# Mixture-of-experts layer: each TensorE width body counts its own items and tests the next, and weights are loaded only for items in use

**Trace summary.** One profiled execution on the slowest core, in us unless ns is written; L12 is line 12 of the kernel. 1 busy time (PEld: TensorE's weight loads), 2 busy tenths in 40 slices (PEclk: granted clock), 3 DMA queues, 4 the chain that ended last, 5 costly groups with the idle time before them and its releaser, 6 DMA issues. The chain is left out here.

```text
span 2684.1 us, 43018 instructions
## 1 busy us (share of the span) xinstructions
PE 2470.5 (92%) x15846; PEld 2063.6 (77%) x15847; DVE 869.1 (32%) x2112; ACT 540.3 (20%) x1064; POOL 352.1 (13%) x398
## 2 busy tenths in 40 slices
PE   8978998994999889999999999999999999999697
PEld 4534665553767789989889899999999999999443
DVE  3335665443212112222223223222222322222264
ACT  4323554221010111111111111111111111111344
POOL 2000300122010110010111111111111112111011
PEclk9999999995999999999999999999999999999899
DMA  5000102004343456667778788889899999989540
GB/s 181 0 8 3 67 1 81 32 24 133 118 146 125 164 178 195 220 204 233 242 238 267 234 259 275 256 279 295 280 290 284 291 287 287 291 288 292 214 149 39
DMA packets 451244, 499.93 MB, mean 186 GB/s; under 512 B 31657, under 2 KB 433081, under 8 KB 450097
## 3 DMA queue, kind: packets, MB, share of 16 engines
q1 hardware_dynamic: 419680, 464.48, 53.5%
q0 software_dynamic: 31472, 34.15, 4.0%
HBM read 507.76 MB, written 59.08 MB: 211 GB/s over the span
## 5 line engine op out<-in xcount | busy, mean ns | idle before, releaser
L1474 PE MATMUL ps<-rowsT,raw 128*128 128x128 f32 (+6 forms) x8192 | 1099.7, 297 | 79.5 <-issue 79.5
L1474 PEld LDWEIGHTS ps<-rowsT,raw 128*128 128x128 f32 x8192 | 1051.0, 193 | 128.1 <-issue 88.6
L1474 PE MATMUL ps<-act_f,raw 128*128 128x128 f32 (+6 forms) x4096 | 583.0, 297 | 0.0
L1474 PEld LDWEIGHTS ps<-act_f,raw 128*128 128x128 f32 x4096 | 528.4, 191 | 23.6 <-issue 2.3
L1368 POOL DMA_INDIRECT y_choices<-y_out,idx_now x96 | 95.9, 999 | 1274.5 <-ACT y_out L1389 1222.2
L1420 DVE TENSOR_SCALAR yT<-ps,bias_now 128x128 f32<-128x128 f32 (+2 forms) x256 | 100.1, 392 | 478.3 <-PE ps L1474 477.6
L1405 ACT ACTIVATE sig<-gate 128x256 f32<-128x256 f32 (+2 forms) x128 | 61.7, 482 | 920.7 <-DVE gate L1443 920.7
L1449 DVE TENSOR_SCALAR up<-ps,bias_now 128x128 f32<-128x128 f32 (+2 forms) x256 | 100.3, 392 | 437.1 <-PE ps L1474 437.1
L1443 DVE TENSOR_SCALAR gate<-ps,bias_now 128x128 f32<-128x128 f32 (+2 forms) x256 | 100.3, 392 | 372.5 <-PE ps L1474 368.8
L1380 ACT ACTIVATE rowsT<-ps 128x128 f32<-128x128 f32 (+2 forms) x264 | 80.5, 313 | 681.1 <-PE ps L1484 680.0
L511 PE MATMUL ps<-ring,work 128*128 128x512 f32 (+1 forms) x384 | 159.2, 572 | 1.7 <-DVE ring L393 1.7
(11 more groups left out here) (271 smaller groups left out, 1664.2 us busy)
## 6 DMA issues: line engine op xcount, KB each, us to landing
raw<-in_w_gate_up SPq DMA_DIRECT2D x262, 1024.0 KB, 5.3
raw<-in_w_down SPq DMA_DIRECT2D x128, 1024.0 KB, 5.6
choices<-y_choices SPq DMA_DIRECT2D x8, 2048.0 KB, 8.1
xa<-in_x SPq DMA_DIRECT2D x16, 512.0 KB, 10.2
ring<-in_w_in SPq DMA_DIRECT2D x4, 1440.0 KB, 16.1
ring<-in_w_out SPq DMA_DIRECT2D x2, 2048.0 KB, 11.2
h_rows<-ring SPq DMA_DIRECT2D x8, 512.0 KB, 2.6
late_weights<-in_w_ple_gate SPq DMA_DIRECT2D x8, 512.0 KB, 6.0
```

The costliest lines, as they stand in the source:

```text
L1474: last = nc.tensor.matmul(bank[:, 0:n], raw[u % RAW][:, k, c * P:(c + 1) * P], x[:, k, 0:n], start=(k == 0), stop=(k == KD - 1))
```

**Old kernel.**

| what | value |
| --- | --- |
| time, median of 3 runs | 2696.62 us (2685.61 to 2702.41) |
| the profiled execution | 2686.11 us, span 2684.1 us |
| TensorE busy | 2470.5 us, 92% of the span |
| DMA in the second half of the expert stage (1800 to 2400 us) | 285 to 291 GB/s, busy share 0.90 to 0.92 |
| loads of 1 MB of weights | 262 of w_gate_up, 128 of w_down |

**Reference program.**

```python
def expert_block(args):               # one expert's tokens; w_gate_up is 1024 x 2048, w_down 1024 x 1024
    e, xb = args
    gu = xb @ w_gate_up[e] + b_gate_up[e]
    g, u = jnp.split(gu, 2, axis=-1)
    g = jnp.minimum(g, SWIGLU_LIMIT)
    u = jnp.clip(u, -SWIGLU_LIMIT, SWIGLU_LIMIT)
    act = (u + 1.0) * (g * jax.nn.sigmoid(SWIGLU_ALPHA * g))
    return act @ w_down[e] + b_down[e]
...
y = jax.ops.segment_sum(y_rows * row_w[:, None].astype(y_rows.dtype), row_tok, num_segments=N)
```

**Patch.** The loop and its shared end are gone from TensorE's program. Each body adds 1 to a register that holds the item's number, tests the next item's class against its own width and against the narrower ones, and jumps straight to the body that fits, or, with none, past all of them. SyncE asks for the next item's first six units only if that item's class is above 0, and its closing waits count one load less for each buffer.

```diff
--- before.py
+++ after.py
@@ -1166,34 +1166,27 @@
             last.then_inc(sorted_psum, 1)
-def width_tests(nc, eng, cls):
-    ahead = []
+def width_tests(nc, eng, cls, widest, at):
+    for w in range(widest, 0, -1):
+        eng.br_eq(cls, w, on_true=f"width_{w}", on_false=f"{at}_not_{w}")
+        nc.switch_bb(f"{at}_not_{w}")
+    eng.br("widths_passed")
+def width_bodies(nc, eng, cls, item):
     here = nc.cur_bb
-    eng.br_eq(cls, 0, on_true="width_end", on_false="width_is_not_0")
-    ahead.append(nc.switch_bb("width_is_not_0", parent=here))
-    for w in range(1, len(WIDTHS)):
-        eng.br_eq(cls, w, on_true=f"width_{w}", on_false=f"width_is_not_{w}")
-        ahead.append(nc.switch_bb(f"width_is_not_{w}", parent=ahead[-1]))
-    eng.br(f"width_{len(WIDTHS)}")
-    nc.switch_bb("width_end", parent=here)
-    return ahead
-def width_bodies(nc, eng, ahead, exit_ahead):
-    eng.br("widths_passed").branch_hint(exit_ahead)
+    width_tests(nc, eng, cls, len(WIDTHS), "first")
     eng.addr_align(256)
-    here = nc.cur_bb
     for w in range(len(WIDTHS), 0, -1):
-        with nc.body(f"width_{w}", parent=ahead[w - 1], valid_engines=[eng.engine]):
-            yield WIDTHS[w - 1]
-            eng.br("width_end")
+        with nc.body(f"width_{w}", parent=here, valid_engines=[eng.engine]):
+            yield WIDTHS[w - 1], eng.snap(item, min_val=0, max_val=MAX_ITEMS - 1)
+            eng.reg_add(item, item, 1)
+            width_tests(nc, eng, cls, w, f"after_{w}")
             eng.addr_align(256)
     nc.switch_bb("widths_passed", parent=here)
@@ -1300,28 +1293,36 @@
                     sp.wait_ge(rows_gathered, 16 * CH)
                 load_unit(u, first)
-            def load_item(i):
+            def load_ahead(i, after):
+                for u in range(RAW):
+                    unit_used(sp, i, N_UNITS - RAW + u)
+                    load_unit(u, after)
+            def load_item(i, last_may_come):
                 this = sp.value_load(m.items[0:1, bass.ds(i, 1)], min_val=0, max_val=E - 1)
                 after = sp.value_load(m.items[0:1, bass.ds(i + 1, 1)], min_val=0, max_val=E - 1)
-                for u in range(RAW, N_UNITS + RAW):
+                for u in range(RAW, N_UNITS):
                     unit_used(sp, i, u - RAW)
-                    load_unit(u % N_UNITS, this if u < N_UNITS else after)
+                    load_unit(u, this)
+                if last_may_come:
+                    with sp.If(class_of(sp, i + 1) > 0):
+                        load_ahead(i, after)
+                else:
+                    load_ahead(i, after)
             with sp.Fori(0, KD) as i:
-                load_item(i)
+                load_item(i, False)
                 sp.dma_start(late.w_gate[:, bass.ds(i, 1), :], w_ple_gate.rearrange(
                     "l (k p) n -> p (l k) n", p=P)[:, bass.ds(i, 1), :]).then_inc(late.loaded, 16)
                 sp.dma_start(late.p_sb[:, bass.ds(i, 1), :], p.rearrange(
                     "l b (t p) d -> p (l b t) d", p=P)[:, bass.ds(i, 1), :]).then_inc(late.loaded, 16)
             sp.dma_start(late.w_proj, w_ple_proj.rearrange("l (k p) n -> p (l k) n", p=P)).then_inc(late.loaded, 16)
             for i, _ in items(sp, KD):
-                load_item(i)
+                load_item(i, True)
             n_items = sp.value_load(m.items[0:1, 3 * TAB:3 * TAB + 1], min_val=E, max_val=MAX_ITEMS)
             for r in range(RAW):
-                sp.wait_ge(unit_loaded[r], n_items * (16 * N_UNITS // RAW) + 16)
+                sp.wait_ge(unit_loaded[r], n_items * (16 * N_UNITS // RAW))
             sp.sem_inc(m.mark, 1)
         @block.gpsimd
@@ -1506,11 +1507,9 @@
             class_reg = pe.alloc_register("width_class")
             pe.reg_load(class_reg, m.items[0:1, TAB:TAB + 1])
-            exit_ahead = pe.mark_branch_hint_location()
-            pe.addr_align(256, offset=8, max_nops=0)
-            with pe.Fori(0, MAX_ITEMS) as i:
-                ahead = width_tests(nc, pe, pe.snap(class_reg))
-            for n in width_bodies(nc, pe, ahead, exit_ahead):
+            item = pe.alloc_register("item")
+            pe.reg_mov(item, 0)
+            for n, i in width_bodies(nc, pe, class_reg, item):
                 pe.wait_ge(rowsT_ready, i * KD + (KD - 1))
                 for u in range(GU_UNITS):
                     unit_here(i, u)
```

**Outcome.** The edit saved 3.0% of the run time.

The kernel after takes 2612.95 us (median of 4 runs, 2610.04 to 2619.78), against 2694.24 us for the kernel before in the same comparison: a ratio of 0.9697, 95% interval 0.9677 to 0.9717. That is 81 us less, where 16 were forecast and 2650 us was the lower end of the range.

The account below looks back on a forecast made before the run. The prediction took TensorE to bound the expert stage. Short gaps 12 us, stage end 2 us and a few from long gaps made some 16 us off 2696.6, so 2680 us, range 2650 to 2698.

Parts of the forecast that it names:

- TensorE is the bound: Expert stage: TensorE runs its products back to back; the change can remove only what lies inside 32 gaps totalling 79.5 us.
- Short gaps: About 25 gaps of 0.85 to 1.9 us between TensorE's items: one jump instead of three leaves about half, gaining 12 us.
- Long gaps: Seven TensorE gaps of 5.5 to 11.4 us, mostly after a body's first run: most stay, a few microseconds gained.
- The end of the stage: GpSimd's drain sets the expert stage's end; without the six unused loads its last scatter may land 1 to 2 us sooner.
- The other side: Changes of width become long gaps: five more of 5 to 10 us and a late exit, against 12 gained; about 2715 us.
- all long gaps gone: Alternative case for TensorE's expert stage: every long gap disappears, and the kernel takes near 2640 us.

**Why the prediction was wrong.**

The main cause of the 81 us: in the kernel before, the code that all TensorE bodies (the unrolled code for the items of one width, an item being one expert's rows) jumped back to, loop end and class tests, lay ahead of all bodies, and was no longer at hand when a body had run for the first time. Seven times in the expert stage TensorE waited 5.5 to 11.4 us with packets of code arriving, 50.8 us in all, and was then granted a clock of 0.50 to 0.52 over the next 3.3 us. Six of these gaps follow a body's first run; the seventh, 10.6 us, is the change from 320 to 200 rows, past an unused body. After the change a body jumps to its own start or to the next body in use, and of all these gaps only that seventh is left, with 6.7 us. With shared tests alone put back, the expert stage grew by 49.9 of the 76.0 us that it had lost, and code packets stood in the gaps again.

The traces show code in packets of 16.4 KB, and one to three of them in every long gap of the kernel before. How much code TensorE holds is not shown. In the kernel before, while the 128 body ran for the first time four packets came in, and from the start of its second run it ran 17 times without a single one; an estimate from this is that at least about four packets are held.

Point by point:

- *TensorE is the bound, and what can be gained lies in its 79.5 us of gaps.* Right in place, and too tight as a limit: the products behind a long gap were slow as well. At a granted clock of 0.50 TensorE did 15 products in 3.3 us instead of 29, and the same 8192 products became 12.1 us shorter once the gaps were gone. The sum had no term for this. With the bodies laid narrowest first, and long gaps back by it, they were 12.9 us longer again.
- *Short gaps: one jump instead of three leaves half, 25 times 0.5 us, 12 us.* Right in mechanism, too small in size. The 25 short gaps held 28.7 us (79.5 less 50.8) and those of after 7.8 us (14.5 less 6.7), 20.8 us less. Between items of 128 rows the gap went from 1.07 us to about 0.70 without the loop (tests still shared), and to 0.33 to 0.38 with each body's own tests.
- *Long gaps: most of them stay, because the new body too jumps back for the first time after its first run.* This is the step that failed. It took the observation (the gap follows a body's first run) for the cause (a jump not made yet). The runs show another: the target's code was not at hand and had to be fetched, with one to three packets on q8 in each such gap. A body's own start is one body away and was still held, for no second run waits longer than 0.39 us any more; the shared end was not. The six long gaps behind a first run went, and the seventh fell from 10.6 to 6.7 us, 44.2 us in all. With the bodies laid narrowest first, the same jumps in the same order cost five long gaps and 40.3 us more, at the changes of width, and another 6.3 us ahead of the first product; and a hint that asked early for the shared end, in the kernel before, took the gap after the 128 body's first run from 5.45 us to 1.39.
- *The end of the stage gives 2 us at most, since GpSimd is last there.* Right: from TensorE's last transpose to GpSimd's drain it was 10.6 us and is 9.7 us, although TensorE itself arrives 9.5 us sooner after its work. The unused loads put back made the stage 0.8 us longer.
- *The other side, 2715 us, if changes of width became long gaps.* They did not, because the next narrower body is next in the program and was read ahead: the first 128 item starts after 0.24 us, and after 5.26 us with one packet when the bodies are laid narrowest first. The sum for this side was loose as well: five times 5 to 10 us against 12 us gained gives 2710 to 2735 us. The prediction also named the case that came close to what happened, all long gaps gone and some 2640 us, but outside its range; its 2640 was still 27 us too high, for the most part (21 us) for want of the half clock behind the gaps and the full size of the short ones.

The sum as it should have been: 44.2 us of long gaps, 20.8 of short ones, 12.1 of products back at full clock, 77.1 us, against 76.0 measured in the stage.

Left open: why the second 200 item lost 11.43 us before but only 1.21 us with shared tests and no loop, why the first run of the 320 body was followed by 1.44 us only, what exactly the remaining gap of 6.7 us at the unused body waits for (one packet is in it), and how many packets TensorE holds.

**What to carry to other kernels.**

Idle time called "issue" that comes after the first run of a large block of code, and not after the third, is a question to the code queue: look for code packets in the gap before taking it for the price of a jump (here 5.45 us behind the first run of the 128 body, with one packet in it). Where a loop chooses among large bodies, let each body decide what comes next and lay the bodies in the order in which they will be run; here that order alone was worth 40 us of the stage, and 6 us more at the entry to it. And look behind every such gap on TensorE for a stretch of lower clock; here it was 0.50 over 3.3 us and cost about 2 us a gap (12.1 us for six gaps gone).

**What the runs showed of the hardware.**

- A gap of TensorE at a jump with one or two packets of code (16.4 KB each) in it took mostly 5 to 7 us; the longest were 10.6 us with two packets and 11.4 us with three. A jump back to a body's own start leaves 0.33 to 0.39 us between the last transpose of one 128 item and the first product of the next.
- After 5.5 us of idle time the granted clock was 0.50 for the next 3.3 us. After gaps of 1.07 us it stayed at 1.00 (1751.6 to 1755 us of the kernel before), and the 256 products of such an item took 28.85 us each time.
- A hint at a jump far ahead of it hides the fetch (5.68 us became 1.12 at the second 136 item), but 4.77 us were then lost two products into the first 128 item, with one packet of code in that gap, and 2.98 us after 24 products of the 160 item.
- Runs of the same code ahead of the expert stage differ by some 10 us (it was reached at 662.76 us in the kernel after, at 672.47 us with the unused loads put back): granted clocks of 0.89, 0.98 and 1.00 were seen from 208 to 300 us. Gains of this size are better read as the length of a stage than of the kernel.
